# Alternating two attention mixers tile by tile, on one core

## The diff under test

The order of the tiles becomes a list of stretches. In a stretch of two mixers even positions are tiles of the first and odd positions tiles of the second: swa with fox, and cmp with sel. diff and win stay alone. The first mixer of a pair uses a second set of buffers (lane 0): queries, keys, bias and values of its own; cmp takes its queries from sel's buffers. Probabilities, their transposes and lane 0's values move into x1, which is free at that time. All 28 slopes and four sinks are loaded once at the start of attention in two DMAs, and no job loads its own. The first loads and preparations of a stretch are issued outside the loop over rounds.

```diff
--- before.py
+++ after.py
-GROUPS = [
-    dict(name="diff", rounds=4, k=32, prev=7, q=(C_DQ, 64, 32), kk=(C_DK, 64, 32), v=(V_D, 64, 0), y=(0, 64, 0), job=0),
...
+GROUPS = dict(
+    diff=dict(name="diff", k=32, prev=7, q=(C_DQ, 64, 32), kk=(C_DK, 64, 32), v=(V_D, 64, 0), y=(0, 64, 0), job=0),
+    swa=dict(name="swa", k=64, prev=1, q=(C_SQ, 128, 64), kk=(C_SK, 64, 0), v=(V_S, 64, 0), y=(256, 128, 64), job=8),
+    fox=dict(name="fox", k=64, prev=7, q=(C_FQ, 128, 64), kk=(C_FK, 128, 64), v=(V_F, 128, 64), y=(512, 128, 64), job=12),
+    cmp=dict(name="cmp", k=64, prev=0, q=None, kk=None, v=None, y=(768, 128, 64), job=16, gate=0),
+    sel=dict(name="sel", k=64, prev=7, q=(C_NQ, 128, 64), kk=(C_KS, 0, 0), v=(V_KS, 0, 0), y=(768, 128, 64), job=20, gate=1),
+    win=dict(name="win", k=64, prev=4, q=(C_NQ, 128, 64), kk=(C_KW, 0, 0), v=(V_KW, 0, 0), y=(768, 128, 64), job=24, gate=2),
+)
+STRETCHES = [(("diff",), 4), (("swa", "fox"), 2), (("cmp", "sel"), 2), (("win",), 2)]
...
-        neg_slope = at_("neg_slope", [P, 2])
-        sink = at_("sink", [P, 2])
-        neg_sink = at_("neg_sink", [P, 2])
+        neg_slope = at_("neg_slope", [P, NJOBS])
+        sink = at_("sink", [P, NH])
+        neg_sink = at_("neg_sink", [P, NH])
         sink_exp = at_("sink_exp", [P, 8])
         bias = at_("bias", [P, 2, T])
-        probs = at_("probs", [P, 4, T])
-        probs_t = at_("probs_t", [P, 2, 8, P])
+        bias_side = at_("bias_side", [P, 2, 256])
+        probs = x1[:, 0:4, :]
+        probs_t = x1[:, 4:6, :].rearrange("p a (b q) -> p a b q", q=P)
...
+        qb_side, ka_side, kb_side = ([at_(f"{n}_side{i}", [P, T], F32R) for i in range(2)] for n in ("qb", "ka", "kb"))
+        vb_side = [x1[:, 6 + i, 0:NT * HD].rearrange("p (t d) -> p t d", t=NT) for i in range(2)]
...
+class Stretch:
+    def __init__(self, names, rounds, before):
+        self.mixers = [Mixer(GROUPS[n]) for n in names]
+        self.rounds, self.n = rounds, len(names)
+        self.period = 16 * self.n
+        self.lanes = [1] if self.n == 1 else [0, 1]
+        self.steps = before.steps + before.period * before.rounds if before else 0
+        self.biased = before.biased + 2 * before.rounds * sum(m.has_bias for m in before.mixers) if before else 0
+        self.valued = before.valued + 2 * before.rounds * sum(m.has_values for m in before.mixers) if before else 0
+        self.split = before.split + 8 * before.rounds * (before.mixers[-1].prev >= 4) if before else 0
+        self.factored = before.factored + before.rounds * before.factors_per_round if before else 0
+        self.factors_per_round = 8 if self.mixers[0].is_diff else 16 * sum("gate" in m.g for m in self.mixers)
+        self.loaded = [(before.loaded[lane] + 16 * before.rounds * before.loads_of(lane)) if before else 0 for lane in range(2)]
+    def mixer_of(self, lane):
+        return self.mixers[self.lanes.index(lane)] if lane in self.lanes else None
+    def loads_of(self, lane):
+        m = self.mixer_of(lane)
+        return m.loads if m else 0
+    def at(self, k):
+        m = self.mixers[k % self.n]
+        return m, self.lanes[k % self.n], k // self.n // 8, k // self.n % 8
+    def done(self, lane, b):
+        return self.n * (8 * b + 7) + self.lanes.index(lane) + 1
...
+        def number(st, it, k):
+            return it * st.period + (st.steps + k)
+        def loads_before(st, it, lane, b):
+            return it * (16 * st.loads_of(lane)) + (st.loaded[lane] + 16 * st.loads_of(lane))
...
-            if not m.is_fox:
-                sp.dma_start(neg_slope[:, b:b + 1], neg_slopes[ds(it * 2 + (m.g["job"] + b), 1), :].rearrange("a p -> p a"),
-                             allow_slow_non_contiguous=True).then_inc(s_load[b], 16)
...
+        def rounds_of(eng, job):
+            for st, before in zip(stretches, [None] + stretches[:-1]):
+                for b in range(2):
+                    for lane in st.lanes:
+                        last = next((s for s in reversed(stretches[:stretches.index(st)]) if lane in s.lanes), None)
+                        job(st, 0, lane, b, last and number(last, last.rounds - 1, last.done(lane, b)))
+                with eng.Fori(0, st.rounds - 1) as it:
+                    for b in range(2):
+                        for lane in st.lanes:
+                            job(st, it + 1, lane, b, number(st, it, st.done(lane, b)))
...
-            for m in mixers:
-                if m.is_fox:
+            sp.dma_start(neg_slope[:, :], neg_slopes[:, 0:1].rearrange("j a -> a j").to_broadcast([P, NJOBS]),
+                         allow_slow_non_contiguous=True).then_inc(s_slopes, 16)
+            sp.dma_start(sink[:, :], swa_sinks[0:1, :].to_broadcast([P, NH])).then_inc(s_slopes, 16)
+            def load(st, it, lane, b, before):
+                m = st.mixer_of(lane)
+                if not m.loads:
+                    return
+                if m.is_fox and isinstance(it, int) and b == 0:
                     sp.wait_ge(s_ones, 5)
-                with sp.Fori(0, m.rounds) as it:
-                    for b in range(2):
-                        at = it * 16 + (m.steps + 8 * b + 8)
-                        sp.wait_ge(s_qk, at)
-                        sp.wait_ge(s_max, at)
-                        if m.is_swa:
-                            sp.wait_ge(s_sink, at)
-                        load_job(sp, m, it, b)
+                if before is not None:
+                    sp.wait_ge(s_qk, before + 16)
+                    sp.wait_ge(s_max, before + 16)
+                load_job(sp, m, it, b, lane)
+            rounds_of(sp, load)
...
+            def prepare(st, it, lane, b, before):
+                m = st.mixer_of(lane)
+                if m.has_values:
+                    v0, vi, vj = m.g["v"]
+                    cols = ds(it * vi + (v0 + b * vj), HD) if vi else slice(v0 + b * vj, v0 + b * vj + HD)
+                    if before is not None:
+                        pool.wait_ge(s_pv, before + 16)
+                    pool.tensor_tensor(pool_spare[:, 4 * lane + b:4 * lane + b + 1], nil[:, :], nil[:, :], ALU.add).then_inc(s_idle, 1)
+                    pool.tensor_tensor(lanes[lane]["vb"][b][:, :, :], v_tok[:, :, cols],
+                                       nil[:, :].rearrange("p (a d) -> p a d", a=1).to_broadcast([P, NT, HD]),
+                                       ALU.add).then_inc(s_vb, 1)
+                if m.has_bias:
+                    dist = dists[m.name]
+                    if before is not None:
+                        pool.wait_ge(s_max, before + 16)
+                    pool.tensor_tensor(pool_spare[:, 4 * lane + b + 2:4 * lane + b + 3], nil[:, :], nil[:, :], ALU.add).then_inc(s_idle, 1)
+                    if m.is_swa:
+                        pool.tensor_tensor(neg_sink[:, b:b + 1], nil[:, :], sink[:, ds(it * 2 + b, 1)], ALU.subtract).then_inc(s_ones, 1)
+                    pool.tensor_tensor(lanes[lane]["bias"][:, b, 0:dist.shape[1]], dist[:, :],
+                                       neg_slope[:, ds(it * 2 + (m.g["job"] + b), 1)].to_broadcast([P, dist.shape[1]]),
+                                       ALU.mult).then_inc(s_bias7, 1)
+            rounds_of(pool, prepare)
...
-            def scores(m, it, k):
-                b, i = k // 8, k % 8
+            def scores(st, it, k):
+                m, lane, b, i = st.at(k)
+                buf = lanes[1 if m.is_cmp else lane]
+                qb, ka, kb = buf["qb"], buf["ka"], buf["kb"]
                 first, _ = m.span(i)
                 if i == 0:
-                    pe.wait_ge(s_load[b], it * (16 * m.loads) + (m.load_sum + 16 * m.loads))
+                    pe.wait_ge(s_load[1 if m.is_cmp else lane][b], loads_before(st, it, 1 if m.is_cmp else lane, b))
+                pe.wait_ge(s_max, number(st, it, k) + 15)
...
-                    o = bank[:, 2 * (i % 2) + at // 512, 0:min(w - at, 512)]
+                    o = bank[:, 2 * (k % 2) + at // 512, 0:min(w - at, 512)]
...
```

More of the change, by code:

```diff
@@ L737, in build @@
         nil = at_("nil", [P, 1])
-        pool_spare = at_("pool_spare", [P, 2])
+        pool_spare = at_("pool_spare", [P, 8])
         vb = [at_(f"vb{i}", [P, NT, HD]) for i in range(2)]
+        qb_side, ka_side, kb_side = ([at_(f"{n}_side{i}", [P, T], F32R) for i in range(2)] for n in ("qb", "ka", "kb"))
+        vb_side = [x1[:, 6 + i, 0:NT * HD].rearrange("p (t d) -> p t d", t=NT) for i in range(2)]
         first_map = at_("first_map", [P, NT, HD])
         attend(nc, sem, dict(
-            bank=bank, ident=ident, qb=qb, ka=ka, kb=kb, cq=cq, ck=ck, vb=vb, neg_slope=neg_slope, sink=sink, neg_sink=neg_sink,
-            sink_exp=sink_exp, bias=bias, probs=probs, probs_t=probs_t, low=low, total=total, factor=factor,
+            bank=bank, ident=ident, cq=cq, ck=ck, neg_slope=neg_slope, sink=sink, neg_sink=neg_sink,
+            lanes=[dict(qb=qb_side, ka=ka_side, kb=kb_side, vb=vb_side, bias=bias_side),
+                   dict(qb=qb, ka=ka, kb=kb, vb=vb, bias=bias)],
```

(139 more changed lines are left out.)

62 lines of the change are left out of this document (32 added, 30 removed).

## What the kernel has to compute

```python
p = split_cols(h @ w_in[l], IN_SPLITS)
ya = diff_attention(p[0], p[1], p[2], ...)       # "diff": 4 heads, two maps each, all earlier keys
yb = swa_sink_attention(p[3], p[4], p[5], ...)   # "swa": window of 128 keys, one extra logit (sink) per head
yc = forgetting_attention(p[6], p[7], p[8], ...) # "fox": all earlier keys, plus a decay ci - cum
yd = nsa_attention(p[10], ...)                   # "cmp": 63 compressed keys; "sel": 1024 keys; "win": 512 keys
...
sc = jnp.einsum('bhqd,bhkd->bhqk', qi, k) + ci[..., None] - cum[:, :, None, :]   # fox
sc = jnp.where(tpos[:, None] >= kpos[None, :], sc, NEG_INF)
return jnp.einsum('bhqk,bhkd->bhqd', jax.nn.softmax(sc, axis=-1), v)
...
sink = jnp.broadcast_to(sinks..., sc.shape[:-1] + (1,))                          # swa
p = jax.nn.softmax(jnp.concatenate([sc, sink], axis=-1), axis=-1)[..., :-1]
...
o_cmp = jnp.einsum('bhqn,bnd->bhqd', pc, vc)                                     # cmp
y = jnp.concatenate([ya, yb, yc, yd], axis=-1) @ w_out[l]
```

## The kernel as it stood

| what | value |
|---|---|
| time, median of three | 2206.69 us |
| the profiled execution | 2210.61 us, span 2208.8 us |
| TensorE busy | 1874.1 us, 85% |
| VectorE, ScalarE, GpSimd busy | 846.6, 384.5, 319.8 us |
| attention, first score matmul to the end of the last product | 473.4 to about 900 us |
| granted TensorE clock in attention, share of full | 1.00 from 480 to 600, 0.50 from 610 to 670, 1.00 from 680 to 740, 0.50 from 750 to 790, 1.00 from 800 to 900 |
| TensorE busy in each 10 us from 560 to 900 | 10.00, except 8.97 (from 590) and 7.07 (from 600) |
| first score matmul of attention | idle 8.54 us before it, ended by a slope's DMA, the last of nine loads |
| the slope's DMA | 128 elements of 4 bytes, issued at 470.80 us |
| DMA busy share in the experts' stage | 90% and more in the last 18 of 40 slices |

### One profiled run, no edit

One profiled execution on the slowest core, in us unless ns is written; L12 is line 12 of the kernel. 1 busy time (PEld: TensorE's weight loads), 2 busy tenths in 40 slices (PEclk: granted clock), 3 DMA queues, 4 the chain that ended last, 5 costly groups with the idle time before them and its releaser, 6 DMA issues. The chain is left out here.

```text
span 2208.8 us, 37012 instructions
## 1 busy us (share of the span) xinstructions
PE 1874.1 (85%) x12241; PEld 1191.7 (54%) x12242; DVE 846.6 (38%) x2088; ACT 384.5 (17%) x961; POOL 319.8 (14%) x678
## 2 busy tenths in 40 slices
PE   5999999569999999798648787898789878889980
PEld 4455559557767788443525454445445545444550
DVE  2211110157744467513345323233324332434335
ACT  2100000037744467311100000000000000000002
POOL 0200000112200021001022212112211212111210
PEclk8999999769958789899569999999999999999995
DMA  6855210223533145301509999999999999999995
GB/s 229 305 165 169 96 57 1 42 60 76 114 80 69 47 100 115 154 0 31 250 10 398 423 423 424 422 397 425 423 420 383 425 423 423 400 408 375 412 393 230
DMA packets 108323, 541.02 MB, mean 245 GB/s; under 512 B 21013, under 2 KB 49805, under 8 KB 74437
## 3 DMA queue, kind: packets, MB, share of 16 engines
q1 hardware_dynamic: 88632, 492.00, 58.3%
q0 software_dynamic: 19600, 47.83, 5.8%
HBM read 518.96 MB, written 42.28 MB: 254 GB/s over the span
## 5 line engine op out<-in xcount | busy, mean ns | idle before, releaser
L1178 PE MATMUL bank<-wg,xe_t 128*64 128x256 f32 x1760 | 234.7, 426 | 87.7 <-DMA wu<-in_exp_w_up 85.0
L1178 PEld LDWEIGHTS bank<-wg,xe_t 128*64 128x64 f32 x1760 | 158.3, 154 | 183.9 <-issue 139.3
L1198 PE MATMUL bank<-wd,act_t 128*64 128x512 f32 x880 | 201.0, 597 | 35.0 <-ACT act_t L1231 34.0
L1209 DVE TENSOR_TENSOR xe_mid<-bank,gain_half 128x512 f32<-128x512 f32 x55 | 38.0, 692 | 486.9 <-PE bank L1162 485.9
L346 PE MATMUL bank<-x,win 128*128 128x512 f32 x480 | 209.2, 593 | 1.9 <-ACT x L383 1.9
L1178 PE MATMUL bank<-wu,xe_t 128*64 128x256 f32 x1760 | 200.4, 379 | 0.0
L1215 ACT ACTIVATE act_h<-bank 128x256 f32<-128x256 f32 (+1 forms) x64 | 26.5, 414 | 980.8 <-PE bank L1178 750.9
L1178 PEld LDWEIGHTS bank<-wu,xe_t 128*64 128x64 f32 x1760 | 144.5, 137 | 45.4
L1241 POOL TENSOR_TENSOR pool_idle<-ones 128x1 f32<-128x1 f32 x254 | 48.3, 190 | 758.8 <-DVE oe L1237 626.0
L1917 ACT ACTIVATE probs<-probs,low 128x128 f32<-128x128 f32 (+3 forms) x224 | 148.7, 664 | 39.7 <-DVE low L1975 37.5
L346 PEld LDWEIGHTS bank<-x,win 128*128 128x128 f32 x480 | 90.8, 191 | 109.0 <-issue 106.3
(11 more groups left out here) (298 smaller groups left out, 2189.4 us busy)
## 6 DMA issues: line engine op xcount, KB each, us to landing
wg<-in_exp_w_gate SPq DMA_DIRECT2D x64, 2048.0 KB, 14.7
wu<-in_exp_w_up SPq DMA_DIRECT2D x64, 2048.0 KB, 21.4
wd<-in_exp_w_down SPq DMA_DIRECT2D x64, 2048.0 KB, 21.8
ada<-in_ada_w SPq DMA_DIRECT2D x24, 1024.0 KB, 5.9
qk_rows<-xt POOLq DMA_DIRECT2D x28, 512.0 KB, 3.5
qb<-qk_rows SPq DMA_DIRECT2D x40, 256.0 KB
ka<-qk_rows SPq DMA_DIRECT2D x32, 256.0 KB
kb<-qk_rows SPq DMA_DIRECT2D x32, 256.0 KB
```

Source lines behind the costliest of these rows:

```text
L1178: mm = pe.matmul(gate_up[buf][h * HB:(h + 1) * HB, i, 0:DF // 2], rows_of_chunk(k, full), w[:, k, h * DF // 2:(h + 1) * DF // 2], **ends)
L1198: mm = pe.matmul(bank[half * HB:(half + 1) * HB, DOWN, :], flat[:, at:at + HB], w, **ends)
```

## On the chip

Faster: a run takes 1.5% less time than it did.

The changed kernel takes 2170.08 us (median of four, 2166.97 to 2176.30) against 2206.62 us for the kernel before in the same runs (2202.09 to 2212.59). The medians differ by 36.5 us, or 1.7%. The ratio over the runs is 0.9846, with a 95% interval from 0.981 to 0.9882, so the kernel is faster by between 1.2 and 1.9%. The profiled execution took 2169.49 us; its span is 2167.6 us.

What follows compares the result with a forecast made beforehand. The prediction took TensorE to set the pace from 588 to 848 us, partly at half clock. Its terms: 2207 - 34 (swa, fox) - 22 (cmp, sel) + 6 (later start) = 2157 us; it predicted 2156 us, range 2136 to 2190 us.

Steps and rivals of the forecast that it cites:

- the clock stays up: In swa, fox, cmp and sel: 2.4 GHz throughout, where TensorE ran about 100 us at half clock before.
- TensorE sets the end here: From 588 to 848 us TensorE sets the pace, so time saved there is saved at the kernel's end.
- swa and fox, at 9.5 and 21.6 us a job and with swa's waits filled, would take 118 us: Swa and fox mixed: four jobs of each at full clock, 118 us instead of 152 us, 34 us less.
- cmp with sel would take 86 us: Cmp and sel mixed: cmp 43.7 to about 23 us, sel 64 us; 108 become about 86 us, 22 us less.
- the new load of all slopes would delay the start by 6 us: Ahead of attention's first queries: one load of 28 slopes, 3584 single elements, starts it 6 us later, an estimate.
- taking away the loads of slopes and sinks removes the gaps ahead of the first fall of the clock: In swa's jobs: taking these loads out removes the gaps before the clock first falls; no separate size given.
- The strongest way to the other side: Swa with fox: light tiles pull the clock down, four pairs take 198 instead of 152 us; ends near 2237 us.

## Review

### Why the prediction was right in direction and too high in the gain

The main cause is TensorE's clock. The same matmuls run at 2.4 GHz all the way through swa, fox, cmp and sel, where the kernel before had long parts at 1.2 GHz: the first fox job took 35.9 us there, the second, at full clock, 21.6 us, and over the whole kernel TensorE is now busy for 45.6 us less with the same 12241 matmuls. Two more matmuls in each tile of swa and cmp, the light tiles, with no mixing at all, held the clock at 1.00 throughout these stages and made the kernel about 11 us faster than the same kernel without them (2194.1 against 2205.6 us), although by the traces they cost about 24 us of TensorE's time. Without that cost the four mixers one after another would need some 213 us, an estimate from the traces; mixed they need 216.4 us, before they needed 260.0 us. So by this estimate the clock pays for the whole gain, and the overlap of one mixer's waits with the other's work, taken over both pairs, pays for nothing. What about the mixing holds the clock is less certain in swa, where it brings more work and also ends TensorE's waits for loads; in cmp there were no such waits.

- That the time would fall because the clock stays up, and that TensorE sets the end here: right. In the two profiled executions the end of sel came 36.7 us earlier, and between the medians the time fell by 36.5 us.
- That swa and fox, at 9.5 and 21.6 us a job and with swa's waits filled, would take 118 us: nearly right. They took 120.3 us instead of 151.6 us, 31 us less where 34 were expected. At full clock and one after the other the jobs take 9.1 and 21.6 us in the traces, 122.8 us for four of each, so the overlap gave an estimated 2.5 us here (3.5 us with swa's mean of 9.4 us).
- That cmp with sel would take 86 us: this is the step that failed. They took 96.1 us, a gain of 12 us instead of 22. Two things were mis-sized. The prediction halved cmp's time with the clock doubled, but a cmp tile takes 0.84 us at 2.4 GHz and 1.44 us at 1.2 GHz, a ratio of 1.7; so cmp's 32 tiles need 26.9 us and not 23. (Its 43.7 us before were not all at half clock either: the first tiles still took 0.84 us.) And mixing was taken to cost nothing. Sel's four jobs took 62.9 us in the kernel with the two added matmuls per light tile, so one after the other the two would be 89.8 us; mixed, they take 6.3 us more. Of that, 2.9 us is idle time of TensorE (4.2 us while cmp and sel run mixed, 1.3 us while sel ran alone), mostly ahead of products, behind VectorE or behind nothing that the trace shows; the other 3.4 us lie in what the trace counts as busy and stay open.
- The Trainium skill, in "TensorE: Matmul & The Clock Gate", section "Single matmul latency", says of a single bf16 matmul that its constant part is about the same in wall-clock time at both clocks. This case's rows, in another type and in pairs, fit that: a pair of cmp's score matmuls takes 0.43 us at full and 0.69 us at half clock, which would be a fixed part of 0.17 us (2 x 0.43 - 0.69, an estimate).
- That the new load of all slopes would delay the start by 6 us: too high, and its size looks right only by luck. The first scores came 2.5 us later, and most of that is the 2.07 us that SyncE took to issue the DMA of the four sinks; the DMA of the slopes was issued in 0.39 us. Another 2.8 us were lost between there and the end of diff, but with only swa and fox mixed, where the same loads are made, this part took 113.4 us against 114.5 us before.
- That taking away the loads of slopes and sinks removes the gaps ahead of the first fall of the clock: this failed too. With nothing mixed and these loads gone, TensorE still waited 0.95 us for keys and 1.16 us for fox's decay rows in swa, and the clock fell; the kernel took 2205.6 us against 2206.0 us. It is the mixing that closes the gaps: while swa and fox run mixed, TensorE is idle for 0.8 us of 120.3 us.
- The strongest way to the other side was that light tiles pull the clock down in the mixed stretch too. They didn't: with a fox tile after each swa tile the clock was 1.00 in every 10 us from 600 us to the end of sel. (Its price of 13.5 us for a swa job at half clock is that of the second job, 13.4 us; the last three averaged 14.4 us, which makes 201 us for the four pairs instead of 198.) Mixing only swa and fox gave 2183.2 us, mixing only cmp and sel 2199.6 us, where the kernel before took 2206.0 us; by the traces the two are worth 21 and 10 us of the stretch.

### What to carry to other kernels

Where a stage of light tiles (few and small matmuls per tile) stands beside one of heavy tiles, look at the granted clock by windows before looking at idle time: TensorE can show 10.00 us busy in each 10 and still run at half clock, and a heavy stage that follows pays as well (the first fox job took 35.9 us instead of 21.6 us). Mixing the two stages kept the clock here, and so did two more matmuls in each light tile, which need no second set of buffers and separate clock from overlap in one run. Price a light tile at full clock from a tile that ran at full clock, and not by halving.

The Trainium skill, in "Perfetto Trace Analysis", section "Optimization Strategy", says that interleaving may help where the most contended engine changes from one regime of a kernel to the next. Here interleaving paid, but by the clock: in fox, cmp and sel alike TensorE was busy for 10.00 us of each 10 before, and the overlap alone came out at 3 to 4 us lost, by the estimate above.

### What the runs showed of the hardware

- In cmp the clock fell with no idle gap on TensorE that the trace shows. It is busy for 10.00 us of each 10 and stays at 0.50, with 36 matmuls in 10 us; with two matmuls of 512 columns more per tile the same stage stays at 1.00, with 56. In swa, with nothing mixed, the fall came behind gaps, with TensorE busy for 8.4 to 9.5 us of each 10.
- Once low, the clock didn't come back at once in heavier work: with nothing mixed it stayed at 0.50 from 630 to 660 us, through most of the first fox job, with TensorE busy throughout. Behind cmp it was back about 6 us into sel. Why fox was slower to bring it back than sel was not tried.
- One DMA of 3584 single elements was issued in 0.39 us and landed in 3.9 us. The DMA of the four sinks behind it, copied to all 128 partitions, took SyncE 2.07 to 2.20 us to issue in all five kernels that have it, where most others take 0.3 to 0.6 us. Whether that comes from the DMA ahead of it or from its own form was not tried.
- What holds TensorE for 2.18 us within the transposes of diff's last tile stays open. The DMA queues were busy for 84% of the time from 575 to 600 us with loads for the mixed stretch. That alone doesn't always do it: with only swa and fox mixed the queues were busy for 79% of the same time, with the same loads, and TensorE had no gap.
